# Eight orders of work in a two-layer decoder trunk: norm's weight split, block making, unit maxima, output products and splits, pair mean, last gate product's reads, last piece's halves

## What was changed

It edits the places below and leaves all arithmetic as it is.

1. Norm: the split of the next weight piece on DVE, and the last three low parts of the second half, come after all its scalings.
2. Projections: the first of two block-making groups comes later within its step.
3. Units: maxima, negated maxima, sums and reciprocals get three buffers for two; unit 0's normalisation comes after unit 2's maximum, the weights of the compressed branch after unit 13's maximum.
4. Output product: the four HGRN tiles' splits (high and low) are moved; three high parts are now made at the end of the projections, where the last projection's product reads its tiles 4 to 7 first. Two output chunks and one weight split take other turns.
5. Pair mean: three matmuls of the next output piece come ahead of the mean's matmul.
6. Last gate product of the first layer: its reads of each tile are signalled one by one, and six tiles are split ahead of the last gate for three.

```diff
 # tiles_dve
-            for k in range(DT):
+            for k in range(DT - 2):
                 scale_dve(dve, 1, k, b[k])
                 if k < 2:
                     low_dve(dve, i, 0, DT - 2 + k)
-                if k + 2 < DT:
-                    b.append(centre_dve(dve, 1, k + 2))
+                b.append(centre_dve(dve, 1, k + 2))
                 if k:
                     low_dve(dve, i, 1, k - 1)
-                if k == DT - 3:
-                    late()
-            low_dve(dve, i, 1, DT - 1)
+            scale_dve(dve, 1, DT - 2, b[DT - 2])
+            scale_dve(dve, 1, DT - 1, b[DT - 1])
+            late()
+            for k in range(DT - 3, DT):
+                low_dve(dve, i, 1, k)
 # ple_pe, ple_act (ple_dve alike)
+            def gates_read(at_, j, need):
...
+                for k in range(DT):
+                    mm = three(pe, ps[:, G_BANK[j], :], ...)
+                    mm.then_inc(sems["mm_done" if k == DT - 1 else "x_read"], 1)
...
             def x_high(j):
-                act.wait_ge(sems["mm_done"], n0 + 11)
+                if j < DT - 1:
+                    act.wait_ge(*upto("x_read", layer, j + 1))
+                else:
+                    act.wait_ge(sems["mm_done"], n0 + 11)
...
-                for j in range(3):
+                for j in range(6):
                     x_high(j)
                 sigm(7)
-                for j in range(3, DT):
+                for j in range(6, DT):
                     x_high(j)
 # in_pe, the last projection
+                if s == N_IN - 1:
+                    mm = multiply(pe, n0 + s, chunk_bank(s), *x_parts, ks=range(KH, DT), last=False, finish=False)
+                    mm.then_inc(sems["hg_free"], 1)
+                    multiply(pe, n0 + s, chunk_bank(s), *x_parts, ks=range(KH), first=False)
 # in_act, at the end
                     exponentials(act, layer, 1)
+                    for g in range(H - 1):
+                        head_hi(act, layer, g)
                     split_hi(act, n0 + N_IN)
+        def head_hi(act, layer, g):
+            act.wait_ge(*upto("hg_free", layer, 1))
+            act.wait_ge(*upto("hg_gated", layer, g + 1))
+            act.activation(xhi[:, 4 + g, :], proj[:, T_HI + g, :], ACT.Copy).then_inc(sems["hg_hi"], 1)
+        def head_lo(dve, layer, g):
+            dve.wait_ge(*upto("hg_hi", layer, g + 1))
+            dve.tensor_tensor(xlo[:, 4 + g, :], proj[:, T_HI + g, :], xhi[:, 4 + g, :], ALU.subtract).then_inc(sems["hg_lo"], 1)
 # in_dve
-                if s in (LATE - 2, LATE - 1):
-                    cut_blocks(s - LATE + 2)
+                if s == LATE - 1:
+                    cut_blocks(1)
...
+                if s == LATE - 2:
+                    cut_blocks(0)
...
             gated(dve, layer, H - 1)
+            head_lo(dve, layer, 0)
             split_lo(dve, n0 + N_IN)
+            head_lo(dve, layer, 1)
 # turns of the units
-        HG_HI = {0: (0, 1), 1: (2, 3)}
-        HG_LO = {1: (0, 1), 2: (2, 3)}
-        CHUNK_TURNS = (2, 4, 6, 7, 12, 15, 18, 21)
-        SPLIT_TURNS = (2, 4, 5, 10, 13, 16, 19, 21, 24, 25, 26)
+        CHUNK_TURNS = (2, 4, 6, 7, 12, 15, 19, 22)
+        SPLIT_TURNS = (2, 4, 5, 6, 13, 16, 19, 21, 24, 25, 26)
 # row_max, exponentials, normalise: mx, nb, sums, rec, e_sink
-            m2, nb2, es = mx[:, n % 2, :], nb[:, n % 2, :], e_sink[:, n % 2, :]
+            m2, nb2, es = mx[:, n % 3, :], nb[:, n % 3, :], e_sink[:, n % 3, :]
 # heads_pe
+            att_piece(4, (0,), ATT_BANK[4], last=False)
             m0_pe(pe, i_norm)
-            att_piece(4, range(KH), ATT_BANK[4])
+            att_piece(4, range(1, KH), ATT_BANK[4], first=False)
 # heads_act, between(n)
-                for g in HG_HI.get(n, ()):
-                    act.wait_ge(sems["mm_done"], w0)
...
+                if n == 0:
+                    head_hi(act, layer, H - 1)
 # heads_dve (the compressed weights were in between(SC_TURN + 1))
             for n in range(UNITS + 4):
-                if n == 1:
-                    normalise(0)
                 if 1 < n < UNITS:
                     row_max(dve, layer, n)
-                for g in HG_LO.get(n, ()):
...
+                if n == SC_TURN + 2:
+                    weights_cmp()
+                if n == 2:
+                    head_lo(dve, layer, 2)
+                    head_lo(dve, layer, 3)
+                    normalise(0)
```

More of the change, by code:

```diff
@@ L114, in build @@
                 "mean_mm": 2, "sq_mm": 2, "d2_out": 2, "v_out": 2, "r_out": 2,
-                "x_hi": DT, "x_lo": DT, "half_mm": (1, 2, 1), "y_half": (2, 4, 2), "sq_half": (2, 4, 2), "scaled_a": DT, "affine_a": DT, "x_hi_a": DT, "x_lo_a": DT,
+                "x_hi": DT, "x_lo": DT, "x_read": DT - 1, "hg_free": 1, "half_mm": (1, 2, 1), "y_half": (2, 4, 2), "sq_half": (2, 4, 2), "scaled_a": DT, "affine_a": DT, "x_hi_a": DT, "x_lo_a": DT,
                 "scaled_b": DT, "affine_b": DT, "x_hi_b": DT, "x_lo_b": DT,
@@ L270, in multiply @@
                 mm.then_inc(sems["mm_done"], 1)
+            return mm
         def multiply_first(pe, n, banks, layer):
@@ L723, in gates_of @@
                 multiply(pe, n0 + at_, G_BANK[j], lambda k: xhi[:, k, :], lambda k: xlo[:, k, :])
+            def gates_read(at_, j, need):
+                n = n0 + at_
+                pe.wait_ge(*upto("e_done", layer, need))
+                pe.wait_ge(sems["lo_done"], n + 1)
+                for k in range(DT):
+                    mm = three(pe, ps[:, G_BANK[j], :], whi[:, n % SPLIT, k, :], wlo[:, n % SPLIT, k, :], xhi[:, k, :], xlo[:, k, :],
+                               k == 0, k == DT - 1)
+                    mm.then_inc(sems["mm_done" if k == DT - 1 else "x_read"], 1)
             def behind(h, k):
@@ L738, in ple_pe @@
             if layer < DEPTH - 1:
-                gates_of(10, 7, 5)
+                gates_read(10, 7, 5)
             else:
@@ L888, in build @@
         anyv = place(at_m, "anyv", [P, 1])
[L889 to L893, removed]
+        mx = place(at_m, "mx", [P, 3, 2])
+        nb = place(at_m, "nb", [P, 3, 2])
+        sums = place(at_m, "sums", [P, 3, 2])
+        rec = place(at_m, "rec", [P, 3, 2])
+        e_sink = place(at_m, "e_sink", [P, 3, 2])
         assert at_m[0] <= STAGE_END
@@ L1109, in in_pe @@
                     pe.wait_ge(*chunk_out(layer, 2 if s == 4 else s - 2))
-                multiply(pe, n0 + s, chunk_bank(s), lambda k: xhi[:, k, :], lambda k: xlo[:, k, :])
+                x_parts = (lambda k: xhi[:, k, :], lambda k: xlo[:, k, :])
+                if s == N_IN - 1:
+                    mm = multiply(pe, n0 + s, chunk_bank(s), *x_parts, ks=range(KH, DT), last=False, finish=False)
+                    mm.then_inc(sems["hg_free"], 1)
+                    multiply(pe, n0 + s, chunk_bank(s), *x_parts, ks=range(KH), first=False)
+                else:
+                    multiply(pe, n0 + s, chunk_bank(s), *x_parts)
                 n = s - FIRST_STEP
@@ L1533, in exponentials @@
             if kind == SWA:
-                act.activation(e_sink[:, n % 2, :], e_sink[:, n % 2, :], ACT.Exp)
+                act.activation(e_sink[:, n % 3, :], e_sink[:, n % 3, :], ACT.Exp)
             for hh in range(2):
                 e = act.activation(prob[n % 3][:, hh, 0:w_], ps[:, score_bank(n) + hh, score_cols(n)], ACT.Exp, scale=SCALE,
-                                   bias=nb[:, n % 2, hh:hh + 1], accum_out=sums[:, n % 2, hh:hh + 1])
+                                   bias=nb[:, n % 3, hh:hh + 1], accum_out=sums[:, n % 3, hh:hh + 1])
             e.then_inc(sems["exp_done"], 1)
@@ L1733, in between @@
             def between(n):
-                for g in HG_HI.get(n, ()):
-                    act.wait_ge(sems["mm_done"], w0)
-                    act.wait_ge(*upto("hg_gated", layer, g + 1))
-                    act.activation(xhi[:, 4 + g, :], proj[:, T_HI + g, :], ACT.Copy).then_inc(sems["hg_hi"], 1)
+                if n == 0:
+                    head_hi(act, layer, H - 1)
                 if n == GATE_TURN:
@@ L1842, in between, with weights_cmp @@
                     dve.tensor_tensor(p_cmp, sc, st_cmp[:, 0, :, None].broadcast_to([P, UN, NC]), ALU.subtract).then_inc(sems["sc_sub"], 1)
[L1843 to L1851, removed]
+            def weights_cmp():
+                dve.wait_ge(*upto("sc_exp", layer, 1))
+                then(dve, "dve", dve.tensor_reduce(st_cmp[:, 1, :], p_cmp[:, :, 0:N_CMP], AX.X, ALU.add))
+                then(dve, "dve", dve.reciprocal(st_cmp[:, 2, :], st_cmp[:, 1, :]))
+                for g in range(2):
+                    gc = gates[:, :, :].rearrange("p i (h b) -> p b i h", b=3)[:, 0, :, 2 * g:2 * g + 2]
+                    rc = st_cmp[:, 2, 2 * QT * g:2 * QT * (g + 1)].rearrange("p (i s) -> p i s", s=2)
+                    then(dve, "dve", dve.tensor_tensor(rc, rc, gc, ALU.mult))
+                dve.tensor_tensor(p_cmp, p_cmp, st_cmp[:, 2, :, None].broadcast_to([P, UN, NC]), ALU.mult).then_inc(sems["pc_done"], 1)
```

(13 more changed lines are left out.)

## The computation

```
for i in range(DEPTH):          # 2 layers, x is 512 tokens x 1024
    x = layer_norm(alpha * x + 0.5 * swiglu(x, ffn_w_gu[i, 0], ffn_w_down[i, 0]))
    h = x @ w_in[i]             # 26 tiles of 128 columns
    y = concat(nsa(h), sliding_window(h), hgrn2(h) * silu(h_gate)) @ w_out[i]
    x = layer_norm(alpha * x + y)
    x = layer_norm(alpha * x + 0.5 * swiglu(x, ffn_w_gu[i, 1], ffn_w_down[i, 1]))
    x = x + sigmoid(x @ ple_gate_w[i] + ple_gate_b[i]) * (p[i] @ ple_w[i])
```

## The kernel as it stood

| | before |
|---|---|
| median of 3 executions | 2204.78 us (2204.4 to 2205.59) |
| profiled execution, own time | 2204.12 us |
| its span | 2201.8 us |
| PE busy (share of span) | 2174.5 us (99%) |
| PE weight loads busy | 1799.7 us (82%) |
| DVE busy | 1128.9 us (51%) |
| ACT busy | 904.5 us (41%) |
| POOL busy | 86.2 us (4%) |
| granted PE clock in all 40 slices | 90% of full speed or more; mean 1.0 |

### Its profile

One profiled execution on the slowest core, in us unless ns is written; L12 is line 12 of the kernel. 1 busy time (PEld: TensorE's weight loads), 2 busy tenths in 40 slices (PEclk: granted clock), 3 DMA queues, 4 the chain that ended last, 5 costly groups with the idle time before them and its releaser, 6 DMA issues.

```text
span 2201.8 us, 30757 instructions
## 1 busy us (share of the span) xinstructions
PE 2174.5 (99%) x12675; PEld 1799.7 (82%) x12675; DVE 1128.9 (51%) x1966; ACT 904.5 (41%) x1457; POOL 86.2 (4%) x72
## 2 busy tenths in 40 slices
PE   9999999999999999999999999999999999999999
PEld 8888888887678888888888888898876788888888
DVE  4333344898867333343643333358988663333454
ACT  4222223656656222222532222256576552222244
POOL 0000011000000000011000000110000100000110
PEclk9999999999999999999999999999999999999999
DMA  5333333323123333332333333333331233333322
GB/s 169 99 100 98 89 96 92 93 66 106 58 68 87 96 96 96 104 92 86 101 96 97 100 100 87 98 82 94 84 102 44 64 100 96 96 96 106 88 89 72
DMA packets 384219, 202.76 MB, mean 92 GB/s; under 512 B 17360, under 2 KB 381776, under 8 KB 384080
## 3 DMA queue, kind: packets, MB, share of 16 engines
q1 hardware_dynamic: 383520, 200.15, 32.0%
q10 hardware_dynamic: 560, 0.66, 0.1%
HBM read 198.68 MB, written 2.10 MB: 91 GB/s over the span
## 4 chain that ended last, share of the span: by engine, by line
PE 79%; DVE 12%; ACT 5%; issue 2%; DMA 1%; SPq 0%; POOL 0%; DVEq 0%; ACTq 0%
PE banks L254 24%; PE banks L255 24%; PE banks L256 24%; DVE att L1320 2%; DVE lev L1282 2%; DVE w_lo L246 1%; ACT xhi L353 1%; ACT xT L354 1%; PE banks L1581 1%; ACT w_hi L240 1%; PE banks L1506 1%; PE banks L305 1%; PE banks L1568 1%; PE banks L311 1%; DVE lev L1292 1%
## 5 line engine op out<-in xcount | busy, mean ns | idle before, releaser
L246 DVE TENSOR_TENSOR w_lo<-w_raw,w_hi 128x1024 fp32r<-128x1024 f32 (+2 forms) x370 | 449.7, 1218 | 833.2 <-ACT w_hi L240 833.0
L254 PE MATMUL banks<-xhi,w_hi 128*128 128x512 f32 (+1 forms) x1936 | 757.5, 391 | 5.1 <-ACT lev L1139 2.1
L255 PE MATMUL banks<-xlo,w_hi 128*128 128x512 f32 (+1 forms) x1936 | 748.8, 387 | 0.0
L256 PE MATMUL banks<-xhi,w_lo 128*128 128x512 f32 (+1 forms) x1936 | 748.7, 387 | 0.0
L240 ACT ACTIVATE w_hi<-w_raw 128x1024 fp32r<-128x1024 f32 (+2 forms) x370 | 375.7, 1017 | 807.7 <-PE banks L256 791.3
L254 PEld LDWEIGHTS banks<-xhi,w_hi 128*128 128x128 f32 x1936 | 364.5, 188 | 83.5 <-issue 3.2
L256 PEld LDWEIGHTS banks<-xhi,w_lo 128*128 128x128 f32 x1936 | 363.5, 188 | 74.7
L255 PEld LDWEIGHTS banks<-xlo,w_hi 128*128 128x128 f32 x1936 | 363.8, 188 | 72.0 <-issue 1.0
L254 PE MATMUL banks<-hhi,w_hi 128*128 128x512 f32 (+1 forms) x792 | 293.4, 371 | 0.0
L256 PE MATMUL banks<-hhi,w_lo 128*128 128x512 f32 (+1 forms) x792 | 289.5, 366 | 0.0
L255 PE MATMUL banks<-hlo,w_hi 128*128 128x512 f32 (+1 forms) x792 | 289.4, 365 | 0.0
(11 more groups left out here) (275 smaller groups left out, 1913.0 us busy)
## 6 DMA issues: line engine op xcount, KB each, us to landing
w_raw<-in_ffn_w_gu_dram SPq DMA_DIRECT2D x176, 512.0 KB, 3.9
w_raw<-in_ffn_w_down_dram SPq DMA_DIRECT2D x64, 512.0 KB, 4.0
w_raw<-in_w_in_dram SPq DMA_DIRECT2D x48, 512.0 KB, 4.1
w_raw<-in_ffn_w_down_dram SPq DMA_DIRECT2D x32, 384.0 KB, 3.5
w_raw<-in_w_out_dram SPq DMA_DIRECT2D x32, 256.0 KB, 2.9
w_raw<-in_ple_gate_w_dram SPq DMA_DIRECT2D x16, 512.0 KB, 3.7
w_raw<-in_cmp_k_w_dram SPq DMA_DIRECT2D x16, 256.0 KB, 3.0
w_raw<-in_cmp_v_w_dram SPq DMA_DIRECT2D x16, 256.0 KB, 3.4
```

What stands on the lines that cost most here:

```text
L246: dve.tensor_tensor(part_view(wlo, n), raw_view(split_at[n]).rearrange("p k n -> p (k n)"), part_view(whi, n), ALU.subtract).then_inc(sems ...
L254: pe.matmul(bank, w_hi, x_hi, start=first, stop=False)
L255: pe.matmul(bank, w_hi, x_lo, start=False, stop=False)
L256: return pe.matmul(bank, w_lo, x_hi, start=False, stop=last)
```

## A guess before measuring

TensorE, busy for 99% of the span, bounds the kernel, so only its waits can be won: the places sum to 8.5 us, less 2 us handed on, so 2204.8 - 6.5 = 2198.3 us, range 2193.5 to 2203.

## On the chip

Run time went down by 0.65%.

| | before | after |
|---|---|---|
| median, same chip | 2204.91 us (2204.32 to 2205.59, 6 runs) | 2190.58 us (2190.01 to 2191.43, 6 runs) |
| ratio after to before | | 0.9935, 95% interval 0.9922 to 0.9948 |
| span of the profiled execution | 2201.8 us | 2188.8 us |

The account below looks back on a forecast made before the run.

Parts of the forecast that it names:

- pair mean: Pair mean: three matmuls go ahead of a 0.8 us wait, twice; both waits should vanish, 2 us.
- last gate product: Last gate product: tiles are free while it still runs; its 0.8 us wait goes, 1 us with the tail.
- first output chunk: Output chunk 0: its 1.7 us wait for low parts should go, three high parts being made before the units; 2 us.
- scores behind maxima: Units, scores behind the exponentials: an earlier maximum shortens some of 3.8 us of waits; half taken, 2 us.
- norm: Norm's second half: last two scalings precede a 1.22 us split, but a late low part can stall PE; 1 us of 4.2.
- block making: Projections, block making ahead of the gate eviction: nothing certain of a 2.1 us wait; 0.5 us taken.
- turns of chunks and splits: Output product, chunks and weight split in other turns: the forecast gave this no term in its sum.
- handed on to later waits: Mostly among the units: engines in order pass part of the gain to the next wait; 2 us taken off.
- The strongest way to the other side: First output chunk: three ACT high parts make PE wait some 2 us more per layer; about 2207 us; slower 0.05.

## Review

### Why the prediction was wrong

The cause of the outcome: TensorE bounds the kernel, and the change took away about 13 us of its standing still, with no matmul added or removed. TensorE's listed waits fell from 21.7 us to 10.3 in sum, and the span by 13.0 us, since most closed waits gave back more than their idle time: 0.65 us for one of 0.41, 1.3 for 1.04, 1.1 for 0.81. With four of the places alone (norm, block making, units, turns of chunks and splits) the kernel took 2194.15 us against 2204.56, and each place undone in the changed kernel gave its waits back. So the side of the forecast and its mechanism, waits of TensorE that go, were right. Its size was less than half of what was measured, and that came of terms set too small, of one left out, and of a deduction that the runs bear out in a small part only.

| place | forecast, us | measured, us, both traces laid over each other |
|---|---|---|
| pair mean | 2 | 1.3 |
| last gate product | 1 | 1.1 |
| first output chunk | 2 | 1.9 |
| scores behind maxima | 2 | 1.9, with 0.45 handed on taken off |
| norm | 1 | 2.6 |
| block making | 0.5 | 2.6 |
| turns of chunks and splits | not in the sum | 2.6 |
| handed on to later waits | -2 | -0.45 seen (in the scores' row), at most 0.4 more |

The step that the turns were worth nothing failed by 2.6 us. TensorE's waits at the turned weights and at the products behind them (2.8, 0.9 and 0.4 us in the kernel before) were in the list of waits; I left them out, as the diff has no edit at those lines. The edit moves two output chunks of 12 matmuls by one turn of the units each, and one weight split from turn 10 to turn 6. TensorE then waited 0.39 us where it had waited 0.97 for ScalarE's eviction, and the waits of 0.45 and 0.22 us at two other turns went. With the old turns alone put back the changed kernel's rows go back to 2.8, 0.9 and 0.4 us, and the median span grows by 2.6 us. Which of the two chunks or the split closed which wait was not tried apart.

The step that block making was worth 0.5 us, "nothing certain" of a wait of 2.1, failed by 2.1 us. I had TensorE's wait on the gate eviction but did not follow the eviction back. ScalarE had stood idle for 4.03 us, until VectorE's variance, and that instruction stood behind 2.14 us of block making. Three steps back from the wait stood the very instructions that the diff moved. With them put back alone, the span grew by 2.5 us and both waits of 1.0 us returned. VectorE's 0.69 us instruction held TensorE up only because of what its own engine did first. That each engine has its own instruction stream and that they are tied by semaphores alone stands in the Trainium skill, "Trainium Architecture — The Big Picture", section "Inside one NeuronCore", and the trace agrees. The Trainium skill's page "Perfetto Trace Analysis", section "Optimization Strategy", asks to find the gaps on the engine that is optimised for and what blocks it, and then to make those dependencies start sooner; here that took three engines.

The step that the norm was worth 1 us of 4.2, since a late low part can make TensorE wait, failed by 1.6 us. TensorE's 4.2 us behind the norm are four waits of 0.4 us and two of 1.3. The four lay behind the seventh tile of the second half, which the 1.22 us weight split on VectorE held back, and all four went, 0.65 us each; the two of 1.3 us, in the first half of the norm behind the output product, stayed. The low part that now comes behind all scalings made no wait. VectorE made it at 392.46 us in layer 0 before and at 392.46 us after: before, the split had waited 0.46 us for ScalarE's high part and a scaling of 0.42 us stood between it and the low part; after, the scalings fill that wait and the low part follows the split at once. With the old order alone put back, the span grew by 2.9 us.

The step that 2 us are taken off, because engines in order pass part of a gain on, failed by 1.2 to 1.6 us. It has a true core: in each layer the scores after unit 14's waited 0.38 us instead of 0.16 once unit 14's wait of 1.1 us had gone, and went back to 0.16 when that wait came back. Another 0.4 us at most is lost at the start of the projections. Three places were measured with the others and without them and gave the same both times: norm 2.6 us, gate eviction 2.6 and turned weights 2.5 or 2.6, in the kernel with four places and in the one with six. It was not the distance that kept the waits apart, as several among the units lie 2 to 5 us from the next; why these hand nothing on was not traced.

The pair mean was mis-sized the other way, 1.3 for 2 us: each wait of 0.78 us gave back 0.64, and not 0.2 us or more above its row. First output chunk, last gate product and scores came out within 0.1 us of the forecast. For the first chunk that is partly luck: the forecast put it down to the high parts made before the units, and with unit 0's order changed but those parts left alone the place already gave 1.0 us of the 1.9.

The strongest way to the other side was that the three high parts on ScalarE ahead of the weight split would hold up the first output chunk. It did not happen, and ScalarE's row for that split says why. Before, and after, in layer 0:

```profile
560.40 0.63 ACT L240 ACTIVATE w_hi<-w_raw 128x512 fp32r<-128x512 f32 x1 [1.70 <-DMA w_raw<-in_w_out_dram]
```
```profile
557.14 1.67 ACT L1272 ACTIVATE xhi<-proj 128x512 fp32r<-128x512 f32 x3
558.70 0.63 ACT L240 ACTIVATE w_hi<-w_raw 128x512 fp32r<-128x512 f32 x1
```

ScalarE used to wait 1.70 us there for the weights from memory (3.0 us in both layers). It now makes the three parts in 1.67 us while they are on their way, and no wait is left.

### What to carry to other kernels

Where one engine is busy for 99% of the span, list its waits one by one and, for each, follow the releasing engine back until an instruction is reached that waited for nothing; then ask of each edit whether it moves anything on that path, also at lines that the diff does not touch. Take off a discount for gains that are handed on only where the next wait can be named: here one such place took 0.45 us of 14. Work of the bounding engine that is due anyway can fill its wait: three matmuls put ahead of a wait of 0.78 us gave back 0.64.

### What the runs showed of the hardware

A table load took 1.28 us and stood in the path to TensorE (535.09 us in the kernel before), and the next activation began at once, at 536.38. The Trainium skill's page "ScalarE: Activation LUTs", section "What ACT_TABLE_LOAD costs", gives about 1283 ns, which agrees, and about 1380 ns more for a drain at each switch, which no row here shows: the activation ahead ended at 535.06 us.

The arrival of the output product's weights differs from one execution to the next. In layer 0 the changed kernel, the one with the maxima and unit 0's normalisation back and the one with the old turns run the same program up to that point, and ScalarE stood 0, 0.94 and 0 us at it. In the second of these TensorE then lost 0.8 us more in layer 0 than the same edit cost it in layer 1. A term of 1 us in a single trace is not to be trusted without finding its wait: the single trace of the changed kernel with the old turns put back was 1.9 us longer than the changed kernel's, where the median spans of all runs differ by 2.6.
